# Second norm's factor applied behind the up-projection, first residual in quarters, own rows turned last, three buffers opened sooner

### What is the reference?

```python
h = h + rms_norm(mix, norm_mix_post)
hn = rms_norm(h, norm_ffn_pre)
h = h + rms_norm(conv_ffn(hn, w_up, conv_w, conv_b, w_down), norm_ffn_post)

def conv_ffn(h, w_up, conv_w, conv_b, w_down):      # D_FF 2816, width-3 causal conv
    u = causal_dwconv(h @ w_up, conv_w, conv_b)
    g, v = jnp.split(u, 2, axis=-1)
    return (jax.nn.silu(g) * v) @ w_down
```

### Which lines change?

- The factor of the second norm is no longer multiplied into `x2` before the up-projection. `x2` is now `h1` times the gain, and the factor is multiplied into each chunk's result as VectorE copies it from PSUM to a buffer in SBUF (`with_factor`); taps and convolution read this buffer.
- `h1` and `x2` are made in four quarters instead of two halves, and `up0` to `up3` each wait for one quarter. The sum of the second norm's squares stands between `up1` and `up3` on TensorE.
- The squares of the first norm's second half no longer wait for a multiplication of VectorE.
- The own rows of `h1` are turned at the end, and are read from PSUM; their copy on ScalarE is gone.
- In the last chunk, `dn17` (its load too) stands behind all four up-projection blocks; that chunk lies in one bank.
- Three of the homes (`x` 4, 5 and 6) are waited for at an earlier point, and their overlays in SBUF are moved for it.

```diff
@@ stream of weights
-       for name in [f"up{4 * c}", f"up{4 * c + 1}"] + [f"dn{2 * c - 3}"] * (c > 1) + [f"up{4 * c + 2}", f"up{4 * c + 3}"]
-       + [f"dn{2 * c - 2}"] * (c > 0)]
+       for name in [f"up{4 * c}", f"up{4 * c + 1}"] + [f"dn{2 * c - 3}"] * (1 < c < UPC - 1)
+       + [f"up{4 * c + 2}", f"up{4 * c + 3}"] + [f"dn{2 * c - 3}"] * (c == UPC - 1) + [f"dn{2 * c - 2}"] * (c > 0)]
@@ plan
+X_PROBS, X_FREE = (4, 5), 6
...
+        if h in (("x", i) for i in X_PROBS):
+            free[h] = AT["out10"] + 0.5 + i / 100
+        if h == ("x", X_FREE):
+            free[h] = AT["xs7"] + 0.4
@@ SyncE, load
-                    if kind in ("x", "conv"):
+                    if kind == "x" and n_home == X_FREE:
+                        sp.wait_ge(*used("xs7"))
+                    elif kind == "x" and n_home in X_PROBS:
+                        sp.wait_ge(s_T, RT)
+                        sp.wait_ge(s_ssm, 1)
+                    elif kind in ("x", "conv"):
                         sp.wait_ge(s_ol, 2 * KKV)
@@ ScalarE
-            act.wait_ge(s_mg, 1)
+            act.wait_ge(*used("out7"))
             sc.activation(half_of(mix_sq, 1), bank_of(1), ACT.Square).then_inc(s_nsq, 1)
...
             for a in range(2):
-                act.wait_ge(s_h1, a + 1)
+                act.wait_ge(s_h1, 2 * a + 2)
                 sc.activation(half_of(h1_sq, a), half_of(h1, a), ACT.Square).then_inc(s_nsq, 1)
...
-                act.wait_ge(*used(f"up{4 * b + 3}"))
+                act.wait_ge(s_upf, b + 1)
...
-                    src = ps[:, up_bank(b, i), :]
-                    sc.activation(dst[:, i, :], src[:, i * WIN + 2:i * WIN + 2 + OWN], ACT.Identity, scale=w, bias=bias)\
+                    sc.activation(dst[:, i, :], src[:, i, 2:2 + OWN], ACT.Identity, scale=w, bias=bias)\
                         .then_inc(s_tap, 1)
...
-                if c == 2:
-                    act.wait_ge(s_own, 1)
-                    sc.activation(h1_own[:, :], ps[:, 6, :], ACT.Copy).then_inc(s_ownc, 1)
@@ VectorE
-            for a in range(2):
-                step(ve.tensor_tensor(half_of(h1, a), half_of(mix_g, a), over_t(factor[:, WIN:2 * WIN], 4), ALU.mult))
+            for i in range(4):
+                step(ve.tensor_tensor(quarter_of(h1, i), quarter_of(mix_g, i), over_t(factor[:, WIN:2 * WIN], 2), ALU.mult))
                 done()
-                ve.tensor_tensor(half_of(h1, a), half_of(h1, a), half_of(x_own, a), ALU.add).then_inc(s_h1, 1)
-            dve.wait_ge(s_h1, 2)
-            for a in range(2):
-                step(gained(half_of(h1_g, a), half_of(h1, a), vec[:, V_FF:V_FF + KD], 4 * a))
+                ve.tensor_tensor(quarter_of(h1, i), quarter_of(h1, i), quarter_of(x_own, i), ALU.add).then_inc(s_h1, 1)
+                dve.wait_ge(s_h1, i + 1)
+                gained(quarter_of(x2, i), quarter_of(h1, i), vec[:, V_FF:V_FF + KD], 2 * i).then_inc(s_x2, 1)
             dve.wait_ge(s_nsq, 6)
             added(h1_sq[:, :, :], red[:, 0:WIN]).then_inc(s_red, 1)
             dve.wait_ge(s_rn, 4)
-            done()
-            for a in range(2):
-                ve.tensor_tensor(half_of(x2, a), half_of(h1_g, a), over_t(factor[:, 0:WIN], 4), ALU.mult)\
-                    .then_inc(s_x2, 1)
+
+            def with_factor(b):
+
+                dve.wait_ge(*used(f"up{4 * b + 3}"))
+                if b >= 2:
+                    dve.wait_ge(s_fconv, b - 1)
+                ve.tensor_tensor(up_f[b % 2][:, :, :], ps[:, UP_BANKS[b % 4], 0:4 * WIN].rearrange("p (t q) -> p t q", q=WIN),
+                                 over_t(factor[:, 0:WIN], 4), ALU.mult).then_inc(s_upf, 1)
...
-            dve.wait_ge(s_ownc, 1)
+            dve.wait_ge(s_own, 2)
@@ TensorE
-            pe.wait_ge(s_red, 3)
-            halves(1, 0, WIN, ones, red[:, 0:WIN], True, True).then_inc(s_nss, 1)
...
                 if c >= 4 and blocks[0] == 0:
-                    pe.wait_ge(s_fconv, c - 3 + (c == UPC - 1))
+                    pe.wait_ge(s_upf, c - 3)
...
-                    if c == 0 and i % 2 == 0:
-                        pe.wait_ge(s_x2, i // 2 + 1)
+                    if c == 0:
+                        pe.wait_ge(s_x2, i + 1)
...
             for c in range(UPC):
                 up(c, (0, 1))
-                if c > 1:
+                if c == 0:
+                    pe.wait_ge(s_red, 3)
+                    halves(1, 0, WIN, ones, red[:, 0:WIN], True, True).then_inc(s_nss, 1)
+                if 1 < c < UPC - 1:
                     down_block(2 * c - 3)
                 up(c, (2, 3))
+                if c == UPC - 1:
+                    down_block(2 * c - 3)
                 if c > 0:
                     down_block(2 * c - 2)
-                if c == 1:
-                    for a in range(2):
-                        for t in range(4):
-                            ins = mm(ps[a * OWN:(a + 1) * OWN, 6, t * P:(t + 1) * P], h1[:, 4 * a + t, HALO:WIN],
-                                     ident[:, :], start=True, stop=True)
-                    ins.then_inc(s_own, 1)
...
             down_block(KF - 3)
+            own_rows(0)
             pe.wait_ge(s_actf, UPC)
             down(KF - 2, (0, 1)).then_inc(s_used, 1)
             pe.wait_ge(s_actf, UPC + 1)
             down(KF - 1, (0,)).then_inc(s_down, 1)
             down(KF - 1, (1,)).then_inc(s_used, 1)
+            own_rows(1)
```

More of the change, by code:

```diff
@@ L208, in layer @@
         dt_b = over("dt_b", [SH, TOK], o_tr + 7 * TB, top[0])
-        o_probs = o_x + 2 * 4 * KEYT * R_KV
+        o_probs = o_x + 4 * KEYT * R_KV
+        o_short = o_x + X_PROBS[0] * LINE
         kv_tok_hi = over("kv_tok_hi", [P, KEYT, R_KV], o_x, o_probs, F32R)
[L211 to L215, removed]
+        kv_tok_lo = over("kv_tok_lo", [P, KEYT, R_KV], o_x + 7 * LINE, o_part, F32R)
+        probs_t = over("probs_t", [P, KEYT, ROWS], o_probs, o_short, F32R)
+        xs_d = over("xs_skipped", [P, XT, WIN], o_short, o_part)
+        probs = [over(f"probs_{i}", [RW, TOK], o_short + (1 + i) * TB, o_part) for i in range(2)]
+        assert o_probs + 4 * KEYT * ROWS <= o_short and 3 * TB <= 2 * LINE
         o_at = top[0]
@@ L241, in layer @@
         mix_g = over("mix_gained", [P, KD, WIN], o_qlat, top[0])
-        h1_g = over("h1_gained", [P, KD, WIN], o_qlat + TB, top[0])
-        h1_own = over("h1_own", [2 * OWN, D // 2], o_qlat, top[0])
         y_out = over("y_out", [2 * OWN, D // 2], o_qlat + TB, top[0])
@@ L246, in layer @@
         h1_sq = att_sq
+        up_f = [over(f"up_factored_{i}", [P, 4, WIN], o, o_qlat) for i, o in enumerate((o_at + 1024, o_kvhi + TB))]
         o_dec = top[0]
@@ L327, in layer @@
         s_mix, s_mg, s_h1, s_x2 = (sem(n) for n in ("mix_half_done", "mix_gained", "h1_ready", "x2_t"))
-        s_own, s_ownc = sem("h1_turned"), sem("h1_own_ready")
-        s_tap, s_fconv, s_fth, s_actf = (
-            sem(n) for n in ("first_taps", "ffn_conv", "ffn_tanh", "act_ready"))
+        s_own = sem("h1_turned")
+        s_upf, s_tap, s_fconv, s_fth, s_actf = (
+            sem(n) for n in ("up_factored", "first_taps", "ffn_conv", "ffn_tanh", "act_ready"))
         s_down, s_lsq, s_ysum, s_rlast, s_y = (
             sem(n) for n in ("down_piece_done", "y_piece_squared", "y_squares_summed", "rstd_last", "y_out_ready"))
-        def up_bank(c, t):
-            return UP_BANKS[(c + (t % 2 if c == UPC - 1 else 0)) % 4]
         def landed(name):
@@ L449, in _ @@
             after_latent = PLAN.index(HOME_AT["x", 0]) + 1
+            assert after_y < after_latent
             for i in range(AT["B1"], after_y):
@@ L754, in first_taps @@
             def first_taps(b):
-                act.wait_ge(*used(f"up{4 * b + 3}"))
+                act.wait_ge(s_upf, b + 1)
                 if b >= 2:
                     act.wait_ge(s_actf, b - 1)
-                dst = cv[b % 2]
+                src, dst = up_f[b % 2], cv[b % 2]
                 for i in (0, 1, 2, 3) if b < UPC - 1 else (0, 2, 1, 3):
@@ L764, in first_taps @@
                                 vec[:, V_FB + KF + j:V_FB + KF + j + 1]))
-                    src = ps[:, up_bank(b, i), :]
-                    sc.activation(dst[:, i, :], src[:, i * WIN + 2:i * WIN + 2 + OWN], ACT.Identity, scale=w, bias=bias)\
+                    sc.activation(dst[:, i, :], src[:, i, 2:2 + OWN], ACT.Identity, scale=w, bias=bias)\
                         .then_inc(s_tap, 1)
[L769 to L775, removed]
+            for c in range(UPC - 1):
                 first_taps(c)
-                if c == 2:
-                    act.wait_ge(s_own, 1)
-                    sc.activation(h1_own[:, :], ps[:, 6, :], ACT.Copy).then_inc(s_ownc, 1)
+                act.wait_ge(s_fconv, c + 1)
+                sc.activation(th[c % 2][:, :, :], cv[c % 2][:, 0:2, :], ACT.Tanh).then_inc(s_fth, 1)
+            first_taps(UPC - 1)
             for i in range(2):
@@ L782, in _ @@
                 act.wait_ge(s_fconv, UPC + i)
-                act.wait_ge(s_actf, b - 1)
```

(62 more changed lines are left out.)

### Where does the old version spend its time?

How to read it: one execution, slowest core, us unless ns; L and a number is a source line. 1 busy time by engine, 2 the same in 40 slices (tenths; PEclk the granted TensorE clock), 3 DMA queues, 4 the chain that set the end, 5 groups by cost and what they waited for, 6 DMA issues and landing times.

```text
span 284.0 us, 8861 instructions; the slowest of 8 cores (278.9 to 284.0 us)
## 1 busy us (share of the span) xinstructions
PE 253.7 (89%) x3927; PEld 235.1 (83%) x3927; DVE 146.3 (52%) x309; ACT 89.6 (32%) x193; POOL 8.7 (3%) x33
## 2 busy tenths in 40 slices
PE   0689999998999989999989999884699999999981
PEld 0589999898999989999977899773689999999960
DVE  1593565697748388476983931304232334433332
ACT  3690630823222133221372421203240332222241
POOL 8102000000000000000000000000000000000000
PEclk9999999997999999999999999999598888888886
DMA  6997898957987723649804648799789888899921
GB/s 145 293 259 222 273 274 290 261 159 234 272 282 237 231 69 128 224 157 284 294 12 148 177 166 289 253 296 286 256 272 318 276 274 307 267 286 277 295 110 37
DMA packets 20419, 65.25 MB, mean 230 GB/s; under 512 B 3411, under 2 KB 3803, under 8 KB 20381
## 3 DMA queue, kind: packets, MB, share of 16 engines
q1 hardware_dynamic: 20381, 64.68, 72.4%
HBM read 64.41 MB, written 0.26 MB: 228 GB/s over the span
## 4 chain that ended last, share of the span: by engine, by line
PE 72%; DVE 13%; ACT 5%; DMA 3%; issue 3%; SPq 1%; DVEq 0%
PE ps L1268 29%; PE ps L1259 8%; PE ps L1260 7%; PE ps L1261 7%; PE ps L1674 7%; DMA x<-x_t_d 3%; PE ps L1249 3%; PE ps L1481 3%; DVE conv L891 2%; DVE weights_lo L812 1%; PE ps L1561 1%; PE ps L1534 1%; DVE q_squares L1060 1%; PE ps L1392 1%; PE ps L1563 1%
## 5 line engine op out<-in xcount | busy, mean ns | idle before, releaser
L1259 PE MATMUL ps<-x_hi,weights_hi 128*128 128x264 f32 (+1 forms) x208 | 64.8, 311 | 10.4 <-DVE weights_lo L812 9.3
L1260 PE MATMUL ps<-x_lo,weights_hi 128*128 128x264 f32 (+1 forms) x208 | 61.7, 297 | 0.0
L1261 PE MATMUL ps<-x_hi,weights_lo 128*128 128x264 f32 (+1 forms) x208 | 61.5, 296 | 0.0
L1268 PEld LDWEIGHTS ps<-x_t,block 128*64 128x64 f32 x1408 | 56.9, 156 | 2.4 <-issue 1.4
L1268 PE MATMUL ps<-x_t,block 128*64 128x66 f32 x1408 | 56.3, 244 | 1.3 <-DVE x_t L1167 1.3
L1259 PEld LDWEIGHTS ps<-x_hi,weights_hi 128*128 128x128 f32 (+1 forms) x208 | 40.8, 196 | 13.3 <-issue 9.4
L1260 PEld LDWEIGHTS ps<-x_lo,weights_hi 128*128 128x128 f32 (+1 forms) x208 | 41.0, 197 | 0.1
L1261 PEld LDWEIGHTS ps<-x_hi,weights_lo 128*128 128x128 f32 (+1 forms) x208 | 40.7, 196 | 0.0
L1674 PE MATMUL ps<-block,act 128*64 128x256 f32 x176 | 30.8, 438 | 1.3 <-DVE act L1223 0.9
L1179 DVE SCALAR_TENSOR_TENSOR ffn_conv<-ps,halved_gate_taps,ffn_conv 128x64 f32<-128x64 f32 x40 | 9.5, 280 | 40.5 <-ACT ffn_conv L766 40.1
L891 DVE SCALAR_TENSOR_TENSOR conv<-xpad,halved_taps,conv 128x528 f32<-128x528 f32 x30 | 23.1, 769 | 1.1
(11 more groups left out here) (228 smaller groups left out, 350.2 us busy)
## 6 DMA issues: line engine op xcount, KB each, us to landing
block<-w_up_d SPq DMA_DIRECT2D x44, 512.0 KB, 5.4
block<-w_dn_d SPq DMA_DIRECT2D x22, 512.0 KB, 5.4
block<-w_out_d SPq DMA_DIRECT2D x16, 512.0 KB, 5.1
block<-w_xs_d SPq DMA_DIRECT2D x8, 512.0 KB, 5.5
block<-w_z_d SPq DMA_DIRECT2D x8, 512.0 KB, 5.4
x<-x_t_d SPq DMA_DIRECT2D x8, 264.0 KB, 8.4
block<-w_uq_d SPq DMA_DIRECT2D x4, 512.0 KB, 5.5
block<-w_q_d SPq DMA_DIRECT2D x4, 384.0 KB, 9.8
```

The costliest lines, as they stand in the source:

```text
L1259: mm(out, hi[:, w], xhi[:, k, c0:c1], start=k == 0, stop=False)
L1260: mm(out, hi[:, w], xlo[:, k, c0:c1], start=False, stop=False)
L1261: ins = mm(out, lo[:, w], xhi[:, k, c0:c1], start=False, stop=k == KD - 1)
L1268: ins = mm(ps[h * OWN:(h + 1) * OWN, bank, c:c + width], w[:, h * OWN:(h + 1) * OWN], rhs, start=start, stop=stop, skip_group_check=True)
```

### How long did it take before?

| | us |
|---|---|
| time, median of 3 runs (lowest to highest) | 285.71 (285.37 to 287.75) |
| time of the profiled execution | 285.78 |
| its span, slowest core (core 1) | 284.0 |
| spans of the 8 cores | 278.9 to 284.0 |
| busy, core 1: PE / PEld / DVE / ACT | 253.7 / 235.1 / 146.3 / 89.6 |

### What happened to the run time?

Change in run time: -0.68%.

The change makes the kernel a little faster, by less than half of what was forecast: 283.92 us against 286.08 us for the kernel before, measured beside it, a ratio of 0.9932 with a 95% interval of 0.991 to 0.9953, so about 1.9 us (2.2 us by the two medians). The forecast was 280.8 us, with a range of 278.4 to 283.2. The ratios, and the mean spans given further down, leave out executions in which the cores of one die were longer and at a lower granted clock.

A forecast was written before the change was run, and what follows sets the result against it. TensorE, gapless at clock 0.81, was taken to bound the slowest core's feed-forward part; 2.5 + 1.4 + 1.0 - 0.45, about 4.5 us, plus 0.4 for the clock, gave 280.8 us, range 278.4 to 283.2.

The forecast's parts named there:

- The early start of the up-projection: First feed-forward chunk: first up-projection block starts near 197.3 instead of 201.68 us, chunk ends 2.5 us sooner, 0.4 more for clock.
- Own rows and the last chunk: Feed-forward part: turning own rows leaves TensorE's bound part, 1.4 us; moved down block saves about 1 us; new multiplication costs 0.45.
- Taking the own rows out of TensorE's bound part: Feed-forward part: turning the own rows no longer counts in TensorE's bound part, saving 1.4 us.
- The down block moved behind the last up-projection: Last chunk: a down block placed behind the last up-projection shortens the last chain by about 1 us.
- The new multiplication: Last chain: multiplying by the second norm's factor lengthens it by 0.45 us.
- The sum of these terms: Whole change: 2.5 + 1.4 + 1.0 - 0.45, about 4.5 us saved, and 0.4 more for the clock.
- The slowest core stays bound by TensorE: Feed-forward part: the weight stream, near already, moves ahead two to four us, so TensorE still bounds the slowest core.
- the three buffers moving the stream ahead: Weight stream: three homes opened sooner use time in which it stood still, moving it ahead by two to four us.
- The clock of 0.81 as the bound: Feed-forward part, slowest core: TensorE is busy without a gap at granted clock 0.81 and so bounds it.
- The way named for no gain: Stream not ahead; TensorE meets late blocks or gets a lower clock; about 284.5 us; no chance of its own given.

### Why was the prediction wrong?

The time fell by 1.9 us by the ratio, to 283.92, and the forecast was 280.8, 4.9 us less than before. The direction was right. The main cause of the small gain is that the weights bind this part of the kernel twice: their stream ends nearly when it ended before, and their traffic slows the fetch of TensorE's own instructions. With the feed-forward weights cut to an eighth from the 21st up-projection block on, the changed kernel took 271.7 us, and the kernel before with the same cut 275.7 us. So the change is worth 3.3 to 3.9 us on the slowest core where the weights don't bind (4.4 us in the mean span of the cores, 267.3 against 271.7), and 1.9 us with them.

A chunk below is four up-projection blocks with the down-projection blocks set between them. The thin pair shows each term of the forecast by itself; both profiles were at a granted clock of 1.00 from 210 us on, and the first operation behind the first norm's factor came at 193.8 us in the kernel before and at 193.9 us in the changed one (means of the cores, as the figures that follow).

- **The early start of the up-projection: right, and undersized.** It was put at 2.5 us for the end of the first chunk, with 0.4 for the clock. The first chunk was through 7.1 us behind that operation instead of 11.2, so 4.1 us sooner; with the full stream it is the same 7.1 and 11.2 us on core 1. The granted clock of that stretch is part of it: 1.00 from 200 to 205 us in the changed kernel, where the kernel before had 0.50 around idle times of 4.27 and 1.27 us.
- **Own rows and the last chunk: right in kind, and oversized.** Taking the own rows out of TensorE's bound part was put at 1.4 us: the second and third chunk together take 10.6 us instead of 11.2. That is less because VectorE now delays the first down block by up to 1.14 us instead of 0.43. The down block moved behind the last up-projection was put at 1.0 us: the last chunk takes 4.6 us instead of 5.5. The new multiplication was put at 0.45 us of loss: from the last up-projection to the end of the core it is 12.8 us instead of 12.0, as the second half of the own rows now stands there as well.
- **The sum of these terms came out by luck.** It was 4.9 us, and the thin pair has 4.7 in the mean of the cores; the start was 1.2 us too small, and the three others together 1.2 us too large.
- **"The slowest core stays bound by TensorE": this is the step that failed.** Nothing was taken off the sum for waiting on the weights' traffic. The step rested on the three buffers moving the stream ahead by two to four us. They gave one block, and at 250 us the lead was down to about half a block: the last landing was at 270.8 us instead of 271.2, mean of the cores. In the changed kernel 7 of 8 cores end 8.0 to 8.7 us behind that landing; before, it was 7.7 to 12.9 us. What TensorE saved beyond this slack turned into waits for weight blocks, or into waits for instructions on the way there. With the buffers at their old point the changed kernel had a ratio of 0.9962 to the kernel before, with them 0.9932, and in the kernel before alone they gave 1.0018; what the buffers are worth lies within the intervals.
- **The clock of 0.81 as the bound: too narrow a reading.** Six cores of the profile of before were granted 0.81 and had no gaps, and that was taken for the bound. But a core at 1.00 did the same work in the same time. Core 4 first and core 1 then, both before (TensorE busy and matmuls, PEld, DVE, ACT, POOL, then clock, DMA share, GB/s):

```profile
225.00:250.00 25.00, 22.05 (x557) 20.30 (x553) 9.62 (x43) 6.67 (x21) 0.00 (x0) 1.00 0.91 282
225.00:250.00 25.00, 25.00 (x556) 23.60 (x554) 9.19 (x40) 6.41 (x20) 0.00 (x0) 0.81 0.86 287
```

On the two cores at 1.00 TensorE waited 5.3 and 6.1 us in the feed-forward part for its instructions, and on the six at 0.81 not at all. The kernel before also ran beside the later runs with a mean granted clock of 0.95 to 0.985 on every core, where the cores at 0.81 above have 0.925 to 0.935, and took 284.57 and 283.58 us, only 1.5 and 2.5 us less than the 286.08 us beside the changed kernel. After the change six cores are granted 1.00, and TensorE spends 2.7 to 10.2 us in such waits on each of them. The gaps of core 4 of the kernel before were seen and were taken for late weight blocks; but the blocks used behind those that ended at 243.5 and 250.0 us had landed at 224.4 and 235.8.

- **The way named for no gain** (the stream does not move ahead, and TensorE meets late blocks or is granted a lower clock) came about in its first half, with a time of 284.5 against a measured 283.9. The forecast gave it little weight. The lower clock did not come (six cores at 0.81 before, two after), and the wait for instructions, about half of the loss, was not named at all.

The rival reason, that the copy with the factor through VectorE holds TensorE up, is not what took the gain: with thin weights and the same program TensorE runs without a gap at 1.00 from 225 to 250 us. How the loss divides is shown by one pair of profiles on one chip, with the full stream and nearly all cores at 1.00: from the kernel before with the three buffers opened sooner to the changed kernel with them at the old point, TensorE's waits for instructions grew from 5.0 to 7.6 us and its waits for weight blocks from 0.0 to 2.9 us, and the cores ended at 280.0 instead of 281.1 us (means). Taking away only part of the stream fits it: with the last 14 down blocks cut to half the last landing came 6.2 us sooner and the time fell by 3.5 us by the ratios, but 5.7 to 9.5 us of idle time stayed.

The Trainium skill, page "Runtime: NRT & Kernel Launch", section "Instruction fetch mechanics", says that instructions are refilled in blocks of 16 KiB, 256 instructions, over a DMA queue of the sequencer, and that crossing a block costs little, "mostly hidden". On the size the trace agrees: 0.51 MB in 31 packets, and waits 255 to 257 instructions apart. On the cost it does not, under a weight stream with a DMA share of 0.85 to 0.97: such a crossing cost up to 3.15 us in the changed kernel.

### What carries over to other kernels?

Before shortening a compute stage that is fed by a stream of weights, take the time from the last landing to the end on every core, not on the slowest alone: the smallest of these (7.7 us here) is about where the others fall to (8.0 to 8.7 us on seven cores after), and as long as the last landing stays put their distance from it is all that the saving can bring. Read the cores at the full clock too; where they need the same time as those at a lower one, something other than the engine's clock binds. And look whether waits of TensorE marked "issue" (ended by nothing that the profile shows) recur at a fixed number of instructions: then it is the instruction fetch. Here less DMA traffic beside it removed the waits, and the earlier start did not; fewer instructions should help too, which no run here shows.

### What did the runs show of the hardware?

- Fetching TensorE's instructions beside a full weight stream costs up to 3.15 us at a time in the changed kernel. A chunk (four up-projection and two down-projection blocks, 144 matmuls with their weight loads) needs 5.46 us at a clock of 1.00 with thin weights, and took 5.5 to 8.8 us with the full stream; at 0.81 it is 6.48 us and the fetch is mostly hidden (no such wait on six cores before, 2.4 and 2.5 us in all on two after).
- The instruction packet itself is not slower beside the weights: 0.94 us with the full stream and 1.07 us with the thin one (medians). It begins later: 2.6 us instead of 0.3 us behind TensorE's last crossing of a block of 256 instructions (medians).
- Halving 14 blocks of 512 KB didn't halve their cost. With three loads in flight the 256 KB blocks landed in a median of 5.4 us and the 512 KB blocks beside them in 5.5 (slowest core). The DMA share from 210 to 250 us was 0.88 to 0.97 on the cores of the changed kernel, and 0.78 to 0.90 with the halved blocks. Blocks of 64 KB landed in 2.2 to 2.3 us on the slowest core.
- On core 1 of the kernel before the granted clock was 0.50 from 200 to 205 us, around idle times of TensorE of 4.27 and 1.27 us; an idle time of about 1.8 us at the same place left it at 1.00 on all eight cores of the changed kernel.
